# A two-block transformer on eight cores: cross attention by pairs of heads, closing products by column sides, and four gate products moved forward

## The chip, the cores and the metric

The kernel runs on all 8 cores of one Trainium2 chip. The metric is the device time in microseconds of the slowest core, as the median over several executions. The engines are TensorE (PE; PEld is its weight load), VectorE (DVE), ScalarE (ACT), GpSimd (POOL) and SyncE (SP), and SP and POOL start the transfers that matter here.

## The reference, cut to what matters

One sequence of 256 tokens with 1024 channels passes two transformer blocks, all in float32. Of the first block the change touches the cross attention over 256 memory rows (4 heads of 128). Of the second it touches the gated merge of two attention branches, its output product, and the queries of a product-key expert layer (PEER):

```python
# first block
q = (xn @ wq).reshape(b, s, CROSS_HEADS, CROSS_HEAD_DIM)
logits = jnp.einsum('bshd,bmhd->bhsm', q, k).astype(jnp.float32) * (CROSS_HEAD_DIM ** -0.5)
p = jax.nn.softmax(logits, axis=-1)
o = jnp.einsum('bhsm,bmhd->bshd', p, v.astype(jnp.float32)).astype(xn.dtype).reshape(b, s, CROSS_WIDTH)
return o @ wo
...
# second block: ys holds the outputs of the two attention branches
g = jax.nn.sigmoid(merge_logit.astype(jnp.float32)).reshape(B_, S_, N_BRANCH, D_MODEL).astype(h.dtype)
up = jnp.einsum('bsnc,ncd->bsnd', ys, w_branch)
merged = jnp.sum(g * up, axis=2)
return merged @ w_out
...
# expert layer: 8 heads, 16 of 16384 experts each
q = (hf @ wq).reshape(T, PEER_HEADS, 2, PEER_QDIM // 2)
s = jnp.einsum('thpd,hpnd->thpn', q, subkeys).astype(jnp.float32)
s1, i1 = lax.top_k(s[:, :, 0], PEER_TOPK)
s2, i2 = lax.top_k(s[:, :, 1], PEER_TOPK)
...
top_s, pos = lax.top_k(cand, PEER_TOPK)
idx = jnp.take_along_axis(cand_idx, pos, axis=-1)
...
act = jax.nn.gelu(jnp.einsum('cd,chkd->chk', x_c, u[idx_c]).astype(jnp.float32), approximate=False)
out = jnp.einsum('chk,chkd->cd', (w_c * act), v[idx_c])
```

## The kernel before

**The work.** Every core computes the first block for all 256 tokens, and from the second block's keys and values on only what its own 32 tokens need. Weights of the first part are split into a high and a low half and each product is made of three matmuls (mm3, lines 694, 697, 698). The products of a core's own 32 rows are unsplit: the 32 rows are the stationary tile (128x32), and the four column quarters of a 128x1024 weight chunk go to the four strips of 32 partitions of one bank, as 128x256 products (own_chunk, line 892; shown as L896). So 32 rows by 1024 columns stand as 128 partitions by 256 columns.

**The stream.** All weights are one stream of 192 pieces of 128x1024 (512 KB each). The first 132 are split ones: SP loads a piece into one of four raw buffers, ACT rounds its high half (L1526) and DVE makes the remainder (L2047). The last 60 are the own ones. They go to places in SBUF that a plan fixes ahead of time (second_layer at line 123 and landings at line 140): each place says after which own product or which split piece it is free, and SP issues the load when that has come (load_unsplit, line 646), behind the split pieces in its queue. The own products in order: 8 of the query, 4 gate products (merge), 4 of the compression (cw1), 12 gate products, 8 of the two branches, 8 of the output weight, and 16 of the expert queries (pq), 8 for each half of the query columns.

**The banks.** PE writes into a ring of four PSUM banks and four accumulators. jobs() (line 231) lists all bank uses in order: job n may be started once the consumer of job n - 4 has counted up its semaphore. Each engine's program is written out by hand in its own order; an engine waits on semaphores only, so an instruction that waits holds all that stand behind it.

**Cross attention.** Four units (ATT2): tile 0 heads 0 and 1, tile 0 heads 2 and 3, then tile 1 alike. A unit is score (L973), scaling and maximum on DVE (L2084, L2091), exponents on ACT (L1570), four transposes (turn, L993; copied at L1583), and the weighted values (pv, L1022), which DVE multiplies into place (L2107). The query weights come in two slots: cq 0 gives heads 0 and 1, for which ACT makes two copies (L1496), cq 1 gives heads 2 and 3 into a ring bank, copied whole (L1562). Only the first unit's score is made between the two halves of slot cq 1. The outputs are turned by tile (tile_to_T, L952) and split by ACT (L1558) and DVE (L2035). The closing product (proj_acc, L836 on) takes four pieces for tile 0 and then the same for tile 1. Behind each tile come squares (L1485), root, scaling with the gain (L2070), and the new x, which is transposed for the feed forward network (tile_T, L733).

**Gate products.** merges(first, last) (line 909) makes them between the products of the second block's keys and values; two stand ahead of the transposes of the two query rows (L1276), the others further behind, as fillers for exponents.

**Closing.** After the last attention unit PE makes branch 0, the transposes of the second attended rows, branch 1; DVE multiplies both with the gates (L2561); the sum is transposed by PE (mT, L1369) and copied by DVE (L2562); output product; DVE adds x (L2565); quarters_T (L1236) transposes, DVE applies the gain (L2461); first expert query; ACT copies it scaled (L1874); transposes; ACT copies them (L1876); 16 small products with the sub-keys give the list scores (L1411). Expert rows for the later dot products follow (L1399), and then the second query and its list. DVE finds the 16 best of two lists of 128, then of their 256 sums (sixteen: L2585 to L2595), and makes the indices (L2618 to L2634). Each step handles all 256 columns at once and is one semaphore count.

**Experts.** POOL waits for the last query product, as six of the seven gather buffers lie over the weight buffers, and for the indices (routes), and then gathers 32 blocks, each of 128 rows of 8 KB (L1940), into seven buffers in turn; from the eighth on each waits for a product of the earlier expert to be done (expert_used, L1455).

## Time and profile before

| What | Value |
|---|---|
| Median of 3 runs | 645.63 us (645.41 to 646.57) |
| The profiled execution's own time | 644.2 us |
| Its span, core 3 (all cores) | 642.4 us (637.4 to 642.4) |
| Busy share of the span: PE, PEld, DVE, ACT, POOL | 89%, 73%, 66%, 50%, 6% |
| Moved by DMA | 145.27 MB, 226 GB/s on average |

The table is of the profiled execution but for its first line. A span runs from the first to the last instruction of a core; the execution's own time lies 1.8 us above it. The busy shares are averages over stages with different limits, and matmuls are pipelined, so a busy PE is not PE at its peak. In the rows shown later, a line has its start or stretch in us, its duration, engine, line of the kernel, operation, output and inputs by the program's names, the size and the number of instructions, and in brackets how long the engine was idle before and what released it.

### The profile page before, as it was taken

How to read it: one execution, taken by the hardware profiler on the slowest of the kernel's cores; microseconds unless marked ns; L12 is line 12 of the kernel's file. 1: busy time of each engine (PE TensorE's matmuls, PEld its weight loads, DVE VectorE, ACT ScalarE, POOL GpSimd, SP SyncE). 2: the span in 40 equal slices, each digit the busy share in tenths (PEclk: the TensorE clock that was granted, in tenths of full speed). 3: DMA queues.
4: the chain of work that ended last, by engine and by line, in shares of the span. 5: the costliest groups of instructions: out<-in, count | busy, mean ns of one | idle time of the engine just before them, and what ended most of it. 6: DMA issues, size and time to landing. Idle time of an engine off the chain costs nothing.

```text
span 642.4 us, 10995 instructions; the slowest of 8 cores (637.4 to 642.4 us)
## 1 busy us (share of the span) xinstructions
PE 571.5 (89%) x4270; PEld 470.4 (73%) x4270; DVE 425.4 (66%) x797; ACT 321.2 (50%) x582; POOL 38.9 (6%) x53
## 2 busy tenths in 40 slices
PE   2999999999997999999999999999999871977774
PEld 2989998998886789999999888888787530222221
DVE  3888678896586488988888754486743259533343
ACT  4877441685486577556655643386333511211112
POOL 1000000000000000000000000000000004332220
PEclk9999999999999999999999999999999995555555
DMA  8956658234534166977766678539859967999994
GB/s 230 299 170 197 201 194 227 67 123 140 195 103 162 34 191 238 311 275 266 267 229 197 193 244 289 192 102 313 275 171 295 330 221 228 340 345 333 345 345 167
DMA packets 36560, 145.27 MB, mean 226 GB/s; under 512 B 4120, under 2 KB 5528, under 8 KB 32284
## 3 DMA queue, kind: packets, MB, share of 16 engines
q1 hardware_dynamic: 29072, 105.40, 49.9%
q0 software_dynamic: 4752, 33.56, 15.3%
q10 hardware_dynamic: 2684, 5.61, 3.1%
q8 instruction: 34, 0.56, 0.3%
q14 instruction: 18, 0.15, 0.1%
HBM read 144.41 MB, written 1.19 MB: 227 GB/s over the span
## 4 chain that ended last, share of the span: by engine, by line
PE 64%; DVE 15%; DMA 13%; issue 4%; ACT 3%; DVEq 0%; ACTq 0%; POOLq 0%
PE ring L694 11%; PE ring L697 10%; PE ring L698 10%; DMA sb_experts<-experts,sb_area 10%; PE acc L694 6%; PE acc L698 6%; PE acc L697 6%; PE acc L896 3%; DMA sb_raw<-wstream 2%; PE ring L1455 1%; DVE sb_halves L2047 1%; PE acc L1435 1%; PE ring L1022 1%; DVE sb_XL L2003 1%; DMA sb_area<-x 1%
## 5 line engine op out<-in xcount | busy, mean ns | idle before, releaser
L1526 ACT ACTIVATE sb_halves<-sb_raw 128x1024 fp32r<-128x1024 f32 x132 | 137.0, 1059 | 105.3 <-PE ring L694 61.1
L2047 DVE TENSOR_TENSOR sb_halves<-sb_raw,sb_halves 128x1024 fp32r<-128x1024 f32 x132 | 157.4, 1223 | 42.8 <-ACT sb_halves L1526 40.9
L694 PE MATMUL ring<-sb_XH,sb_halves 128*128 128x256 f32 x544 | 155.4, 286 | 1.8 <-DVE sb_halves L2047 1.7
L697 PE MATMUL ring<-sb_XL,sb_halves 128*128 128x256 f32 x544 | 153.9, 283 | 0.0
L698 PE MATMUL ring<-sb_XH,sb_halves 128*128 128x256 f32 x544 | 153.8, 283 | 0.0
L694 PEld LDWEIGHTS ring<-sb_XH,sb_halves 128*128 128x128 f32 x544 | 104.3, 192 | 4.8 <-issue 4.6
L697 PEld LDWEIGHTS ring<-sb_XL,sb_halves 128*128 128x128 f32 x544 | 104.3, 192 | 0.0
L698 PEld LDWEIGHTS ring<-sb_XH,sb_halves 128*128 128x128 f32 x544 | 104.3, 192 | 0.0
L1435 PE MATMUL acc<-sb_xrows,sb_row_hot 64*128 64x512 f32 x64 | 38.5, 704 | 34.8 <-DVE sb_area L2653 31.4
L2653 DVE SCALAR_TENSOR_TENSOR sb_area<-sb_experts,acc 128x1024 f32<-128x1024 f32 x28 | 34.1, 1221 | 44.5 <-DMA sb_experts<-experts,sb_area 41.6
L1435 PEld LDWEIGHTS acc<-sb_xrows,sb_row_hot 64*128 64x128 f32 x64 | 16.1, 308 | 61.0 <-DVE sb_area L2653 41.3
L1891 ACT ACTIVATE sb_area<-sb_area 128x1 f32<-128x1 f32 x32 | 6.5, 202 | 71.7 <-DVE sb_area L2653 71.7
L694 PE MATMUL acc<-sb_halves,sb_hidh 128*128 128x512 f32 x88 | 34.9, 396 | 0.0
L697 PE MATMUL acc<-sb_halves,sb_hidh 128*128 128x512 f32 x88 | 34.8, 396 | 0.0
L698 PE MATMUL acc<-sb_halves,sb_hidl 128*128 128x512 f32 x88 | 34.8, 395 | 0.0
L694 PE MATMUL ring<-sb_halves,sb_XH 128*128 128x256 f32 x112 | 32.8, 293 | 0.2 <-DVE sb_area L2519 0.2
L1455 PE MATMUL ring<-sb_experts,sb_area 128*32 128x256 f32 x224 | 30.2, 634 | 3.0 <-ACT sb_area L1892 3.0
L694 PE MATMUL acc<-sb_halves,sb_XH 128*128 128x512 f32 (+1 forms) x80 | 30.9, 387 | 1.2 <-DVE sb_XL L2035 1.2
L697 PE MATMUL ring<-sb_halves,sb_XH 128*128 128x256 f32 x112 | 31.7, 283 | 0.0
L698 PE MATMUL ring<-sb_halves,sb_XL 128*128 128x256 f32 x112 | 31.6, 282 | 0.0
L1940 POOL DMA_INDIRECT sb_experts<-experts,sb_area x27 | 25.4, 942 | 77.4 <-PE ring L1455 48.1
L698 PE MATMUL acc<-sb_halves,sb_XL 128*128 128x512 f32 (+1 forms) x80 | 29.6, 369 | 0.0
(429 smaller groups left out, 971.7 us busy)
## 6 DMA issues: line engine op xcount, KB each, us to landing
sb_raw<-wstream SPq DMA_DIRECT2D x132, 512.0 KB, 5.1
sb_area<-wstream SPq DMA_DIRECT2D x46, 512.0 KB, 6.6
sb_whole<-wstream SPq DMA_DIRECT2D x14, 512.0 KB, 7.8
sb_area<-gains ACTq DMA_DIRECT2D x3, 512.0 KB, 4.9
sb_area<-mem SPq DMA_DIRECT2D x1, 1024.0 KB, 15.1
sb_area<-consts SPq DMA_DIRECT2D x1, 1024.0 KB, 8.3
relvec<-relrow ACTq DMA_DIRECT2D x1, 1024.0 KB
sb_keys<-keys ACTq DMA_DIRECT2D x1, 1024.0 KB, 11.0
```

Of the source, the lines that this page charges most:

```text
L694: ins = mm(out, w[0], x[0], start=first, stop=False)
L697: mm(out, w[0], x[1], start=False, stop=False)
L698: return mm(out, w[1], x[0], start=False, stop=last)
L896: ins = mm(out[n * TO:(n + 1) * TO, 0:QC], X[:, c // 2, c % 2, :], w[:, n * QC:(n + 1) * QC], start=c == 0, stop=c == last)
L1022: ins = mm(b[:, i * d:(i + 1) * d], attT[0:k, u % 2, (i * nk + j) * P:(i * nk + j + 1) * P], v, start=j == 0, stop=j == nk - 1)
L1435: ins = mm(acc[:, t % 2, h, :], row_hot[0:2 * TO, t % NPAIR, :], xrows[0:2 * TO, h * 512:(h + 1) * 512], start=True, stop=True)
L1455: ins = mm(ring[n * TO:(n + 1) * TO, 0, 0:QC], coef[:, t * TO:(t + 1) * TO], experts[t % NUV][:, at:at + QC], start=t == 0, stop=t == TO - 1)
L1526: A(hi[:, r, :], raw[:, r, :], ACT.Copy).then_inc(S("hi_ready"), 1)
L1891: link(A(gel[:, t:t + 1], act_sum[:, t:t + 1], ACT.Gelu))
L1940: G.indirect_dma_start(experts[t % NUV], None, a["experts"], bass.IndirectOffsetOnAxis(idx[:, t:t + 1], 0)).then_inc(S(f"gathered{t % NUV} ...
L2047: tt(lo[:, r, :], raw[:, r, :], hi[:, r, :].bitcast(F32), ALU.subtract).then_inc(S("lo_ready"), 1)
L2653: stt(out=product[:, t % 2, :], in0=experts[t % NUV][:, 0:DM], scalar=1.0, in1=accf[:, t % 2, :], op0=ALU.mult, op1=ALU.mult, accum_out=ac ...
```

## The change

There are four parts. **Cross attention** goes by pairs of heads: the units of heads 0 and 1 of both tiles come first. The second query slot is projected into an accumulator, and the scores and transposes of heads 0 and 1 stand between its products. The outputs are transposed for each pair of heads (both tiles at once), and the closing product goes by groups of two pieces, tile 0 and tile 1 in turn. **Gate products**: the four products of chunks 4 to 7 move from behind to directly ahead of the query rows' transposes, all later ones stand one place earlier, and the order of the pieces in the stream follows. **Closing**: branch 1, the output product and the first query are made as two sides of 128 columns, each side in a ring bank of its own, and the steps between them (gates, transposes, addition, gain, copies, list scores) go side by side; the rows of the output weight and the query weight are laid out so that a side supplies whole chunks. The second attended rows are transposed ahead of branch 0. The second query is made whole, after the first list's scores and the expert rows; before, its first product stood ahead of the first list. DVE takes the first eight of each side's list by itself. **Gathers**: POOL waits for each buffer for the products that read the pieces in it, and the buffers are taken in another order.

The diff, cut to its core:

```diff
--- before.py
+++ after.py
...
-    s += [("merge", i) for i in range(2)]
+    s += [("merge", i) for i in range(4)]
     s += [("cw1", j) for j in range(2)]
-    s += [("merge", i) for i in range(2, 8)]
+    s += [("merge", i) for i in range(4, 8)]
...
-    for k in (FV, FV + 2):
-        order += some(2) + [("s", k), ("s", k + 1)] + some(2)
+    order += some(4)
+    order += some(2) + [("s", FV), ("s", FV + 1)] + some(2)
+    order += [("s", FV + 2), ("s", FV + 3)] + some(2)
...
+EXPERT_SLOTS = (1, 4, 2, 3, 5, 0)
+NEXT_TO_LAST = 6
+
+
+def slot_clear(n):
+
+
+    slot = EXPERT_SLOTS[:NUV - 2] + (NEXT_TO_LAST,) + EXPERT_SLOTS[NUV - 2:]
+    return max(q - NSPLIT + 1 for q in range(NSPLIT, NPIECE) if LANDS[q][0] // 2 == slot[n])
...
-        return [(kind, t, [2 * i, 2 * i + 1], 256) for t in range(2) for i in range(2)]
+        return [(kind, t, [2 * i, 2 * i + 1], 256) for i in range(2) for t in range(2)]
...
-        experts = [sb(f"experts{r}", at + r * 2 * DM, 2 * DM) for r in range(NUV - 1)]
+
+        experts = [sb(f"experts{r}", at + r * 2 * DM, 2 * DM) for r in EXPERT_SLOTS]
...
-        experts.append(area[:, further_at:further_at + 2 * DM])
+        experts.insert(NUV - 2, area[:, further_at:further_at + 2 * DM])
...
+                n = 2 if use == 2 else 4
+                groups = [[c] for c in range(single)] + [list(range(c, c + n)) for c in range(single, last, n)]
...
+            def first_heads(u):
+                score(u)
+            pe.wait_ge(S("acc_free"), NT)
+            proj_T(("cq", 1), ("cq", 1), X2, None,
+                   {(0, 0): lambda: first_heads(c0), (0, 3): lambda: first_heads(c0 + 1), (1, 1): lambda: turn(c0),
+                    (1, 4): lambda: turn(c0 + 1)})
+            pv(c0)
+            pv(c0 + 1)
+            score(c0 + 2)
+            score(c0 + 3)
+            pe.wait_ge(S("att_out"), c0 + 2)
+            rows_to_T(("coT", 0), oc, 0)
+            turn(c0 + 2)
+                if t == 0 and c % 2 == 0:
+                    pe.wait_ge(S("coT_ready"), c // 2 + 1)
+            def later_heads():
+                pv(c0 + 2)
+                turn(c0 + 3)
+            def later_heads_T():
+                pe.wait_ge(S("att_out"), c0 + len(ATT2))
+                rows_to_T(("coT", 1), oc, 2)
+                     {(0, 1): later_heads, (1, 0): lambda: pv(c0 + 3), (1, 1): later_heads_T, (1, 3): lambda: tile_T(3, 0)})
...
-            merges(2, 4)
+            merges(2, 8)
...
-                merges(4, 6)
...
-            merges(6, 8)
+            merges(8, 10)
...
-                merges(8, 10)
+                merges(10, 12)
...
-            merges(10, 11, True)
+            merges(12, 13, True)
             turn(SLC)
-            merges(11, 12)
+            merges(13, 14)
             turn(WIN)
-            merges(12, 13)
+            merges(14, 15)
             pv(SLC)
             pv(WIN)
-            merges(13, 16)
+            merges(15, 16)
...
+            def side_part(b, X, w, side, c, last):
+                for n in range(NQ):
+                    ins = mm(b[n * TO:(n + 1) * TO, 0:P], X, w[:, n * QC + side * P:n * QC + (side + 1) * P],
+                             start=c == 0, stop=c == last)
+                return ins
+            def both_sides(name, key, X, first, last, owed=False):
+                b = [bank((name, side)) for side in range(2)]
+                for c in range(first, last):
+                    w = own_piece(key, c)
+                    ins = side_part(b[0], X(c), w, 0, c, KC - 1)
+                    if owed and c == first:
+                        ins.then_inc(S("own_used"), 1)
+                    side_part(b[1], X(c), w, 1, c, KC - 1).then_inc(S("own_used"), 1)
+            def side_by_side(name, key, X, first, last):
+                b = [bank((name, side)) for side in range(2)]
+                w = {}
+                for side in range(2):
+                    for c in range(first, last):
+                        if side == 0:
+                            w[c] = own_piece(key, c)
+                        ins = side_part(b[side], X(c), w[c], side, c, last - 1)
+                        if side and c < last - 1:
+                            ins.then_inc(S("own_used"), 1)
+                    done(ins, (name, side))
+            attended_T(1, on)
+            pe.wait_ge(S("ysT_ready"), 2)
+            side_by_side("branched", ("branch", 2), lambda c: ysT[:, 2 + c // 2, c % 2, :], 0, 4)
+            for side in range(2):
+                b = bank(("mT", side))
+                for br in range(2):
+                    pe.wait_ge(S("merged"), 2 + side if br else 1)
+                    ins = mm(b[:, 0:P], mg[:, br, side * P:(side + 1) * P], ident, start=br == 0, stop=br == 1)
+                    if side == br == 0:
+                        ins.then_inc(S("own_used"), 1)
+                done(ins, ("mT", side))
...
+            both_sides("mixed", ("wout", 0), lambda c: gT[:, c % NQ, c // NQ, :], 0, NQ)
+            pe.wait_ge(S("mT_ready"), 2)
+            side_by_side("mixed", ("wout", 0), lambda c: gT[:, c % NQ, c // NQ, :], NQ, KC)
+            def side_T(name, src, side):
+                done(nc.tensor.transpose(bank(name)[:, 0:P], src[:, side * P:(side + 1) * P], ident), name)
+            for side in range(2):
+                pe.wait_ge(S("xo_added"), side + 1)
+                side_T(("xT2", side), xo, side)
...
+            both_sides("query", ("pq", 0), u_chunk, 0, 2, owed=True)
             done(squares_sum(bank(("ssum",)), 1), ("ssum",))
+            both_sides("query", ("pq", 0), u_chunk, 2, NQ)
+            pe.wait_ge(S("u_ready"), 2)
+            side_by_side("query", ("pq", 0), u_chunk, NQ, KC)
             pe.wait_ge(S("ld_own_then_keys"), 32)
+            for side in range(2):
+                pe.wait_ge(S("pq_rows"), side + 1)
+                side_T(("pqT", 0, side), pqr[:, 0], side)
+            for side in range(2):
+                pe.wait_ge(S("pq_turned"), side + 1)
+                done(scores(bank(("ps", 0, side))[:, 0:NKEY], side), ("ps", 0, side))
             expert_rows()
+            later_query(0, KC)
...
+            exponents(c0)
+            exponents(c0 + 1)
+            turned_weights(c0)
+            turned_weights(c0 + 1)
+            act.wait_ge(S("first_done"), 3)
+            link(A(cqT[:, 2:4, :], acc[:, 1, 0, :].rearrange("p (k t) -> p k t", k=2), ACT.Copy), "cq_copied")
+            take(("co", 1), 0)
+            exponents(c0 + 2)
+            turned(("coT", 0), 0)
+            turned_weights(c0 + 2)
+            exponents(c0 + 3)
+            turned_weights(c0 + 3)
+            turned(("coT", 1), 2)
...
-            through(pool, ("pq", 7), 1)
...
+                if t < NUV:
+                    pool.wait_ge(S("own_used"), slot_clear(t))
...
+            scaled_scores(c0)
+            scaled_scores(c0 + 1)
+            feed(("cq", 1))
+            weighted(c0)
+            weighted(c0 + 1)
+            scaled_scores(c0 + 2)
+            scaled_scores(c0 + 3)
+            rest_turned(("coT", 0), 0, "coT_ready")
+            take(("co", 1), 0)
+            weighted(c0 + 2)
+            weighted(c0 + 3)
+            rest_turned(("coT", 1), 2, "coT_ready")
...
+            dve.wait_ge(S("merge_sigmoid"), 2)
+            sides = [slice(side * P, (side + 1) * P) for side in range(2)]
+            for side, at in enumerate(sides):
+                link(tt(mg[:, 1, at], mg[:, 1, at], got(dve, ("branched", side))[:, 0:P], ALU.mult), "merged")
+            for side in range(2):
+                b = got(dve, ("mT", side))[:, 0:P].rearrange("p (q t) -> p q t", q=NQ)
+                link(V.tensor_copy(gT[:, :, side, :], b), "mT_ready")
+            for side, at in enumerate(sides):
+                link(tt(xo[:, at], xo[:, at], got(dve, ("mixed", side))[:, 0:P], ALU.add), "xo_added")
+            gain_u = C("g_ffn2", 0, KC).rearrange("p (q h) -> p q h", h=2)
+            for side in range(2):
+                b = got(dve, ("xT2", side))[:, 0:P].rearrange("p (q t) -> p q t", q=NQ)
+                link(tt(uT[:, :, side, :], b, gain_u[:, :, side].unsqueeze(2).to_broadcast([P, NQ, TO]), ALU.mult), "u_ready")
             dve.wait_ge(S("rms_u"), 1)
+            link(V.reciprocal(rstd_u, rms_u), "xe_ready")
...
+        by_side = np.concatenate([span(P * (2 * q + side), P) for side in range(2) for q in range(NQ)])
-            return two_chunks(f["w_out_2"][0], i)
+            return two_chunks(f["w_out_2"][0][by_side], i)
-        return two_chunks(f["peer_wq_2"][0][:, lists], i % 4)
+        return two_chunks(f["peer_wq_2"][0][by_side][:, lists], i % 4)
```

## Rows read from the trace of the kernel before

**Rows 1.** Page, part 4: the chain that ended last, by engine.

```profile
PE 64%; DVE 15%; DMA 13%; issue 4%; ACT 3%; DVEq 0%; ACTq 0%; POOLq 0%
```

**Rows 2.** Windows view, core 3: us, each engine's busy (count), PE clock, DMA share, GB/s.

```profile
240.00:400.00 160.00, 160.00 (x1164) 151.75 (x1163) 124.47 (x190) 91.42 (x126) 0.00 (x0) 1.00 0.74 252
460.00:480.00 20.00, 18.70 (x194) 16.45 (x194) 12.43 (x22) 9.00 (x17) 1.04 (x2) 1.00 0.45 157
480.00:525.00 45.00, 40.83 (x477) 27.23 (x479) 14.79 (x57) 18.01 (x47) 0.96 (x1) 1.00 0.96 315
500.96:520.33 19.37, 16.32 (x257) 9.11 (x257) 3.67 (x12) 6.79 (x18) 0.96 (x1) 1.00 1.00 319
525.00:534.00 9.00, 4.46 (x49) 2.15 (x38) 8.38 (x32) 2.36 (x4) 2.54 (x3) 0.85 0.03 5
534.00:634.00 100.00, 66.49 (x301) 20.90 (x300) 47.52 (x102) 16.42 (x62) 28.52 (x31) 0.50 0.98 336
```

**Rows 3.** Timeline of POOL, 526 to 552: start, us, instruction, idle before and releaser.

```profile
530.92 1.08 POOL L1940 DMA_INDIRECT sb_experts<-experts,sb_area  x1 [27.95 <-DVE sb_area L2632]
...
549.21 0.94 POOL L1940 DMA_INDIRECT sb_experts<-experts,sb_area  x1 [9.96 <-PE ring L1455]
```

**Rows 4.** Timeline of DVE, 499 to 532.

```profile
501.61 0.29 DVE L2129 TENSOR_TENSOR sb_area<-sb_area 128x128 f32<-128x128 f32 x1
...
520.64 0.50 DVE L2585 MAX8 sb_area<-ring 128x8 f32<-128x128 f32 x2 [4.01 <-PE ring L1411]
...
529.83 0.17 DVE L2632 TENSOR_TENSOR sb_area<-sb_area 128x16 uint32<-128x16 f32 x1
```

**Rows 5.** Timeline of PE, 190 to 226: the cross attention.

```profile
191.88 0.28 PE L694 MATMUL ring<-sb_XH,sb_halves 128*128 128x256 f32 x1
...
194.76 1.02 PE L973 MATMUL ring<-sb_area 128*128 128x256 f32 x4
195.43 0.47 PE L694 MATMUL ring<-sb_XH,sb_halves 128*128 128x256 f32 x1
...
208.82 0.63 PE L993 MATMUL ring<-sb_fixc,sb_area 128*128 128x128 f32 x4 [1.06 <-ACT sb_area L1570]
209.29 0.60 PE L952 MATMUL ring<-sb_fixc,sb_area 128*128 128x128 f32 x4
...
211.73 0.47 PE L694 MATMUL acc<-sb_halves,sb_XH 128*128 128x512 f32 x1 [0.95 <-DVE sb_XL L2035]
...
214.54 1.05 PE L1022 MATMUL ring<-sb_area 128*128 128x128 f32 x8
215.35 0.48 PE L694 MATMUL acc<-sb_halves,sb_XH 128*128 128x512 f32 x1
...
224.69 0.48 PE L694 MATMUL acc<-sb_halves,sb_XH 128*128 128x512 f32 x1
```

**Rows 6.** Timelines of ACT, then of DVE, 190 to 226.

```profile
192.14 0.39 ACT L1496 ACTIVATE sb_area<-acc 128x256 f32<-128x256 f32 x1 [0.32 <-PE acc L756]
...
219.61 0.60 ACT L1485 ACTIVATE sb_area<-acc 128x512 f32<-128x512 f32 x1
...
206.02 0.75 DVE L2084 TENSOR_SCALAR sb_area<-ring,sb_small 128x512 f32<-128x512 f32 x1 [0.43 <-PE ring L973]
...
222.27 1.54 DVE L2070 SCALAR_TENSOR_TENSOR sb_area<-sb_area,sb_small 128x512 f32<-128x512 f32 x2
```

**Rows 7.** Timeline of PE, 458 to 470: the query rows' transposes.

```profile
461.11 0.33 PE L1276 MATMUL ring<-sb_fixc,sb_area 128*128 128x128 f32 x1 [0.97 <-DVE sb_area L2517]
```

**Rows 8.** Timeline of PE, 499 to 532: the closing products and the lists.

```profile
500.96 2.37 PE L896 MATMUL acc<-sb_area 128*32 128x256 f32 x40
...
519.86 0.65 PE L1411 MATMUL ring<-sb_keys,sb_area 128*32 128x128 f32 x16 [0.53 <-ACT sb_area L1876]
520.33 1.67 PE L1399 MATMUL ring<-sb_area,sb_fixc 128*32 128x256 f32 x7
...
524.38 0.64 PE L896 MATMUL acc<-sb_area 128*32 128x256 f32 x8 [0.86 <-DMA sb_area<-wstream]
```

More of the change, by code:

```diff
@@ L1026, in attention @@
             def attention(units, u0):
-                steps = len(units) + (2 if units is ATT1 else 1 if units is ATT2 else 0)
-                for i in range(steps):
-                    if i < len(units) and not (units is ATT2 and i == 0):
+                for i in range(len(units) + 2):
+                    if i < len(units):
                         score(u0 + i)
@@ L1428, in spread_row @@
+            quarters_T(("pqT", 1), pqr[:, 1, :])
+            pe.wait_ge(S("pq_turned"), 3)
+            b = bank(("ps", 1))
+            for i in range(2):
+                ins = scores(b[:, i * NKEY:(i + 1) * NKEY], 2 + i)
+            done(ins, ("ps", 1))
             def spread_row(t):
                 if t < 2:
-                    pe.wait_ge(S("pq_rows"), 2)
+                    pe.wait_ge(S("pq_rows"), 3)
                 else:
@@ L1894, in _ @@
             root_ready()
-            act.wait_ge(S("xo_added"), 2)
+            act.wait_ge(S("xo_added"), 3)
             squares(2)
@@ L2579, in _, with eight @@
             topu, bestu, partu = topi.bitcast(U32), besti.bitcast(U32), part.bitcast(U32)
-            def sixteen(values, places, lists, n, source=None, sem="dve_step"):
-                source = lists if source is None else source
+            def eight(values, places, lists, n, source, sem="dve_step"):
                 for k in range(n):
@@ L2590, in sixteen, with next_eight @@
                 link(ins, sem)
+            def next_eight(values, places, lists, n):
                 for k in range(n):
```

206 lines of the change are left out of this document (82 added, 124 removed).

## The prediction

> **What bounds the kernel now.** I read the chain that ended last first [rows 1]: TensorE (PE) holds 64% of the span, and DMA 13%, most of it expert rows at the end. Then the stretches [rows 2], where one sees three regimes. From 240 to 400 us PE is busy all the time, so what is saved ahead of it passes through whole. From 480 to 525 the DMA engines are 0.96 busy with own weight pieces (315 GB/s) while PE is busy 40.8 of 45 us. From 525 to 534 DMA stands nearly idle (0.03), and from 534 to 634 it is 0.98 busy with expert rows: 100 us in which PE is busy two thirds at a granted clock of 0.50, so DMA alone paces them. The hole at 525 to 534 shows that neither weights nor bandwidth hold the gathers back. POOL's first gather starts at 530.92 [rows 3], right behind the addition that makes the first list's indices (529.83 and 0.17, so 530.00); the list's first MAX8 starts at 520.64 [rows 4]. So the end is 111.5 us behind the first gather (642.4 - 530.9), and the change is worth what it takes off the time of that gather.
>
> Does the end really follow the gather? Seven gathers are in flight, and the eighth waits for the first expert's product, 18.3 us behind the first gather [rows 3]. One gather is 128 x 8 KB = 1.05 MB, 3.1 us at 336 GB/s, so seven last 22 us: DMA has about 4 us in hand, and what its start-up adds, before a slow VectorE (DVE) or PE would starve it. I count no gain and no loss behind the first gather.
>
> **The change, part by part.**
>
> *Cross attention.* Before, PE waits here for a copy, for exponents (1.06 at 208.82 is one such wait) and for the turned outputs (0.95 at 211.73) [rows 5]. Now heads 0 and 1, which need slot 0 only, go between the products of slot 1. I walk PE. Steps, from one row's start to the next one's [rows 5]: a score pair 0.67 (194.76 to 195.43; where two stand together I take 0.86, an estimate between this and the pair's duration of 1.02), four transposes 0.44 to 0.47 (208.82 to 209.29), eight instructions of weighted values 0.81 and 0.09 for the change to another product behind them, 0.90 (214.54 to 215.35), two products of the closing weight for one tile 2.81 (211.73 to 214.54), so 1.36 each and 0.09 for the change, one slot 1 step 0.12 (24 from 191.88 to 194.76) and 0.19 more after a foreign one (its duration is 0.47 there).
> The first score now stands ahead of slot 1 and waits for the copy that ends at 192.53 [rows 6]: PE goes on at 192.67 and not at 191.88, a new wait of 0.8. Two scores 1.34, two turns 0.87, 48 steps 5.76 and four returns 0.76 lead to 201.4; two weighted products to 203.2, under which the slot 1 copy is hidden; two scores and the first transposes to 205.4. There it waits again: from the start of a scaling (206.02, [rows 6]) to the turn behind its exponents (208.82) passed 2.8 us, and DVE comes to the third scaling at 204.3, behind two weighted outputs. So the third turn begins at 207.1, a wait of 1.7, and the remainder of the first outputs lets the closing product begin at 208.5, a wait of 1.0. Before it began at 211.73 [rows 5]. But two weighted products, a turn, the second tile's first two products and the second transposes have moved in ahead of tile 0's end: 8.5 us to 217.0, a wait of 0.24, and 2.8 more, so tile 0's sums are done at 220.0 where they were done at 218.8.
> This is what is late next: between that point and the transposes of the new x stand only 2.0 us of products where 4.8 stood. The chain of squares, root, scaling and addition took from 219.61 to 223.81 [rows 6], and ScalarE (ACT) had started it late behind a table load, so it runs at the same time as before. PE therefore waits some 0.9 us for x, and the last product starts at 224.3 and not at 224.69 [rows 5]. The stage gives 0.4. Bounds: if the walk is 1 us too short at tile 0's end, it loses 0.6, and with a second such slip 1.4; if the squares could start 1 us sooner, it gains 1.4.
>
> *Gate products.* Work is only moved. Four products (chunks 4 to 7) now stand ahead of the transposes of the query rows, where PE waited 0.97 for DVE [rows 7]; at 0.43 each they cover it. A short wait for the window keys stays, because DVE's copy of these same transposes is itself 0.4 to 0.7 later. Later slots get two products each as before, so the covers of the exponents stay. Gain 1.0 (bounds 0.7 and 1.2). SP's queue: the places of pieces 12 to 15 come free at about 461 to 462, not at 466 to 474, and the compress pieces' places 9 us sooner, so six loads go out by 468, in a stretch where DMA is 0.45 busy [rows 2]; SP still stands behind a DVE remainder at 466 and then behind the second half of the fv slot near 480, and from there the stream is full as before. I cost this at nothing: the last piece lands near 525 either way.
>
> *Closing.* An own product (four tiles of 128x256, 8 instructions) takes 0.43: five in 2.37 with a tail of 0.2 [rows 8]. The half-width form stands in the list scores: 16 instructions of 128x128 take 0.46 from 519.86 to 520.33 [rows 8], 0.23 for 8. So 20 products (branch 1, output, first query) become 40 halves at nearly the same sum, plus 0.3 in all. The Trainium skill, page "TensorEngine Tiling (Array Packing)", section "Instruction Overhead", puts a fixed cost of some 60 cycles on each matmul and speaks against this; by it, as an estimate, a half would be 188 cycles against 316 for a whole, two halves 1.19 of a whole, and 20 products of 0.43 us 1.6 us longer; the row does not show that cost. What the sides buy is that DVE's or ACT's work on one side stands beside PE's on the other. Before, from 500.96 to 520.33, PE was idle 3.05 of 19.37 us [rows 2], all of it in hand-overs: the attended rows, the merged copy, x, u and the query rows twice (0.53 before the list scores, [rows 8]); a pass on the second engine stands alone in each.
> The walk, with the gate gain taken: attention's last product ends at 500.96 - 1.0 + 0.87 (two more gate products stand ahead of it) = 500.8, its rows are ready 0.94 later (501.90 against 500.96, [rows 4, 8]), and as one gate product remains, PE idles a new 0.5 to 501.75. Transposes 0.24, branch 0 1.73, branch 1 in sides 1.73, merge of both sides 0.9 with the multiply and copy of side 0 hidden: output products from 506.5 to 510.0 (3.46). Side 1's addition, its transposes and the gain of side 0: 1.0. First query with the sum of squares 3.8 to 514.8; copy of side 1, transposes, second copy and scores, the first MAX8 at 516.1 against 520.64. One product of the second query has also left this path (0.43). The lists take their 9.4 as before: indices at 525.5, gather at 526.4 instead of 530.9. Gate and closing together 4.5, so the closing is 3.5 (bounds 2.3, if each of some ten hand-overs costs 0.12 more, and 4.3).
>
> *POOL and DVE behind it.* POOL no longer waits for the last query product but, gather by gather, for the pieces in its own slot. The seventh slot's last piece is the last of all, used near 525.5, and POOL comes to it 7 us behind its first gather: nothing. The second list's scores are ready at about 528, DVE is free at 527.4: DVE is late by under a microsecond, out of the 4 in hand.
>
> *Sum.* 0.4 + 1.0 + 3.5 = 4.9 us off the profiled execution's 644.2 us (span 642.4 and 1.8 around it). The median of the runs, 645.6, stands 1.4 above it; I take the 4.9 off the median: **640.7**.
>
> **Rivals.**
> (a) *Cross attention gives back.* The walk there holds six new orders; if tile 0's sums come 1 to 2.5 us later than I have it, the stage loses 0.6 to 2.1 and the time is 641.7 to 643.2. For it: two exponents chains have less between them than before. Against: 3.2 us of start in hand at the closing product.
> (b) *The stream bounds the first list.* PE waited 0.86 for the next to last piece at 524.38 [rows 8]; seven pieces of 1.66 us sooner, near 512.7, landed the one that the first query needs last. PE wanted it near 517.8 and now wants it near 513. If the stream does not move and a landing is a microsecond late, the gain is 3.9: 641.7; two more and it is 643.7.
> (c) *Slower: the granted clock falls inside the closing.* Some 12 us of PE products lie on the path from 502 to 516. At 1.2 GHz each takes twice as long; if more than 4.9 us of them fall into that, that is, if it falls before about 511, the kernel is slower than before, by up to 7 us (652.7). For it: it does fall, between 525 and 534 (mean 0.85, [rows 2]). Against: it was granted 1.00 all through 480 to 525 with the same waits and more [rows 2], and fell in a stretch where PE was busy 4.5 of 9 us. It may now fall near 520, as the second query's products wait for landings, but that delays only the second list.
> (d) *A half costs as much as a whole.* If a matmul with half the columns took no less time, 0.43 per half, 20 products more would stand on the path: 8.6 us, 649.3 with the 4.9 taken off. It decides from 0.34 per half; the row has 0.23 [rows 8]. The Trainium skill's section "Instruction Overhead" (page "TensorEngine Tiling (Array Packing)") points this way; by its figure the time would be 642.3.
> (e) *No gain:* the change moves the gather but DVE's second list starves the DMA later. It needs over 4 us of delay; the time is then 645.
>
> **Numbers.** Forecast 0.58, (a) 0.14, (b) 0.14, (c) 0.05, (d) 0.02, (e) and other mishaps 0.07. The bounds of the three terms added, -1.4, 0.7 and 2.3 and on the other side 1.4, 1.2 and 4.3, give gains of 1.6 to 6.9, 644.0 to 638.7; this takes in (a) and (b). A measurement can tell about 0.2%, 1.3 us, from no change. Faster 0.84, same 0.10, slower 0.06.
>
> **What would show it.** Right: closing product of cross attention near 208.5, a wait of about 0.9 for x ahead of the transposes near 222, the end of the stage 0.4 sooner; no wait at the second query row transpose; the first list's MAX8 some 4.9 before 520.6, the first gather near 526.0, and the same 111.5 us behind it. Wrong: PE waits on DMA in the first query, half products above 0.3 us, a clock below 1.00 before the first list, or a hole in DMA behind the first gathers.

## The result and the profile after

The changed kernel takes 650.34 us (median of 4, 649.86 to 651.40), the kernel before 645.74: a ratio of 1.0074, 95% interval 1.0061 to 1.0087. It is slower by 4.6 us where 4.9 us less were forecast. The profiled execution took 651.4 us; its slowest core is core 4, with a span of 649.6 us.

The chain that ended last, by engine (it answers to [rows 1]), has a point more of "issue", time in which an engine waited for nothing that the profile shows:

```profile
PE 64%; DVE 14%; DMA 14%; issue 5%; ACT 3%; SPq 1%; DVEq 0%; ACTq 0%; POOLq 0%
```

POOL's first and eighth gather, and on DVE the first list's MAX8 and the addition that makes its indices (they answer to [rows 3, 4]):

```profile
537.08 1.08 POOL L2034 DMA_INDIRECT sb_experts<-experts,sb_area  x1 [35.92 <-DVE sb_area L2740]
...
555.50 0.93 POOL L2034 DMA_INDIRECT sb_experts<-experts,sb_area  x1 [9.37 <-PE ring L1544]
```

```profile
526.56 0.30 DVE L2682 MAX8 sb_area<-ring 128x8 f32<-128x128 f32 x1 [7.46 <-PE ring L1487]
...
536.03 0.17 DVE L2740 TENSOR_TENSOR sb_area<-sb_area 128x16 uint32<-128x16 f32 x1
```

The end still follows the first gather, 112.5 us behind it (649.6 - 537.08; 111.5 before). The loss lies ahead of it: MAX8 comes at 526.6 and not at 520.6. The windows of core 4 (columns as in [rows 2]) show where:

```profile
240.00:400.00 160.00, 160.00 (x1159) 151.56 (x1159) 125.03 (x190) 92.31 (x126) 0.00 (x0) 1.00 0.77 251
460.00:480.00 20.00, 19.87 (x204) 17.92 (x196) 11.58 (x17) 9.62 (x19) 0.16 (x1) 1.00 0.62 209
480.00:503.50 23.50, 22.87 (x255) 17.15 (x258) 8.39 (x29) 13.15 (x36) 0.96 (x1) 1.00 0.94 290
503.95:506.08 2.13, 0.00 (x1) 0.00 (x1) 0.00 (x0) 0.98 (x2) 0.00 (x0) 1.00 0.90 304
506.08:512.38 6.30, 6.30 (x125) 5.44 (x125) 1.15 (x4) 0.00 (x0) 0.00 (x0) 0.73 1.01 337
512.38:514.97 2.59, 0.00 (x1) 0.00 (x0) 0.01 (x1) 0.00 (x0) 0.00 (x0) 1.00 1.01 351
514.97:520.05 5.08, 4.88 (x124) 3.83 (x124) 1.52 (x5) 0.83 (x4) 0.00 (x0) 1.00 1.01 339
520.05:523.46 3.41, 0.00 (x1) 0.00 (x0) 0.00 (x0) 0.31 (x1) 0.00 (x0) 1.00 0.59 233
523.46:537.00 13.54, 9.91 (x134) 5.40 (x133) 9.68 (x39) 3.21 (x8) 0.00 (x0) 0.87 0.02 4
537.00:637.00 100.00, 66.05 (x294) 21.39 (x294) 48.28 (x111) 17.16 (x62) 31.46 (x33) 0.50 0.96 319
```

Three times PE stands still, for 2.13, 2.59 and 3.41 us, with no other compute engine holding it up. The timeline of PE on both sides of each stop:

```profile
503.24 0.71 PE L1398 MATMUL ring<-sb_area 128*32 128x128 f32 x17
506.08 0.42 PE L1398 MATMUL ring<-sb_area 128*32 128x128 f32 x7 [2.13 <-issue]
...
511.99 0.39 PE L1398 MATMUL ring<-sb_area 128*32 128x128 f32 x6
514.97 0.49 PE L1398 MATMUL ring<-sb_area 128*32 128x128 f32 x9 [2.59 <-issue]
...
519.66 0.39 PE L1398 MATMUL ring<-sb_whole,sb_area 128*32 128x128 f32 x6
523.46 0.72 PE L1398 MATMUL ring<-sb_whole,sb_area 128*32 128x128 f32 x17 [3.41 <-issue]
```

The stops cut runs of instructions that belong together (17 and 7 of one 24, 6 and 9 among halves of one product), and they name no releaser. The other cores stop at the same instructions: all eight at the first two (the first as short as 0.21 us on core 0), five also at the third; the stops add up to 3.8 to 8.1 us a core. Between two stops the windows count 125 matmuls and 125 weight loads, then 124 and 124, on each of the three cores counted (1, 4, 5). 250 and 248 recorded instructions, with waits that are not recorded, look like a fixed number: 256. The DMA queues of the page name the candidate, and the DMA view of three stretches (506.10 to 511.60, 511.60 to 513.50, 513.50 to 514.97) shows when it moved (queue and kind, packets, MB, share of 16 engines):

```profile
q8 instruction: 35, 0.57, 0.4%
```

```profile
q1 hardware_dynamic: 505, 1.85, 102.0%
q10 hardware_dynamic: 1, 0.00, 0.0%
...
q8 instruction: 1, 0.02, 5.8%
...
q1 hardware_dynamic: 153, 0.54, 101.5%
```

Queue 8 carries instructions in packets of 0.57 MB / 35 = 16 KB. In the 5.5 us behind the first stop all packets but one small one were of queue 1, the weights. Then came one packet of queue 8, and PE went on 1.5 us behind the stretch that holds it. The same holds on every core: each of the 21 stops ends 0.8 to 1.6 us behind the end of such a packet. And the packets are PE's. The page counts 35 of them for 4430 matmuls and as many weight loads here, 34 for 4270 of each in the kernel before, and 37 for 4622 of each in a later run (e12), always the sum over 256, rounded up. So PE waited for its own program, which came through engines that were busy with weights. The Trainium skill, page "Runtime: NRT & Kernel Launch", section "Instruction fetch mechanics", says that an engine's instructions come in blocks of 16 KiB, 256 instructions, over a queue of their own, and that crossing a block is mostly hidden. The trace agrees on the size (16 KB, some 250 recorded instructions). On the hiding it agrees for the kernel before, where three such packets come from 500 to 530 us without a stop, and not here, where a crossing costs 2.1 to 3.4 us on this core.

A second price comes with the stops. From 506.08 to 512.38, behind an idle PE, the mean granted clock is 0.73, as part of that stretch ran at the lower of the two levels, 1.2 GHz (0.50 from 507 to 510). 125 matmuls take 6.30 us there; on core 1 the same 125 took 4.77 at 0.99. From the last weighted values to the first list's MAX8 the windows view gives, for core 3 before and for core 4 now:

```profile
500.75:520.64 19.89, 16.84 (x260) 9.46 (x260) 3.84 (x13) 6.99 (x19) 0.96 (x1) 1.00 1.00 320
```

```profile
498.93:526.56 27.63, 18.83 (x394) 14.14 (x394) 4.40 (x16) 7.42 (x21) 0.96 (x1) 0.89 0.84 283
```

Over this stretch the mean clock is 0.86 to 0.93 on the eight cores and 1.00 on all of them before. As an estimate, the missing share of the stretch is what the lower clock costs: 1.7 to 3.4 us a core, beside 3.8 to 8.1 for the stops. Without both the stretch would take 16.1 to 17.2 us on each core.

Cross attention and gate products (they answer to [rows 5, 7]):

```profile
190.03 1.70 PE L778 MATMUL acc<-sb_XL,sb_halves 128*128 128x256 f32 x12 [0.36 <-DVE sb_XL L2097]
...
207.97 0.47 PE L716 MATMUL acc<-sb_halves,sb_XH 128*128 128x512 f32 x1 [0.82 <-DVE sb_XL L2122]
...
222.55 0.63 PE L755 MATMUL ring<-sb_fixc,sb_area 128*128 128x128 f32 x4 [0.91 <-DVE sb_area L2157]
...
460.57 0.44 PE L1311 MATMUL ring<-sb_fixc,sb_area 128*128 128x128 f32 x2
```

The closing product begins at 208.0, PE waits 0.91 for x, and the two query rows' transposes follow each other without the 0.97.

### The profile page after: what moved, and what is told of

It reads as the page before. It is cut to its first block, busy times and chain, and to the rows that moved or that the text cites. A ratio compares the mean times of both kernels' runs of the same rounds, so it can differ in the third digit from the quotient of the medians.

```text
span 649.6 us, 11339 instructions; the slowest of 8 cores (641.5 to 649.6 us)
## 1 busy us (share of the span) xinstructions
PE 574.3 (88%) x4430; PEld 476.8 (73%) x4430; DVE 426.6 (66%) x800; ACT 321.8 (50%) x584; POOL 39.3 (6%) x53
## 4 chain that ended last, share of the span: by engine, by line
PE 64%; DVE 14%; DMA 14%; issue 5%; ACT 3%; SPq 1%; DVEq 0%; ACTq 0%; POOLq 0%
PE ring L716 11%; PE ring L719 10%; PE ring L720 10%; DMA sb_experts<-experts,sb_area 10%; PE acc L716 6%; PE acc L720 6%; PE acc L719 6%; DMA sb_cols<-cols 2%; PE acc L924 2%; PE ring L1398 2%; DMA sb_raw<-wstream 2%; DVE sb_halves L2134 2%; PE ring L1544 1%; PE ring L1043 1%; PE acc L1524 1%
## 5 line engine op out<-in xcount | busy, mean ns | idle before, releaser
L716 PE MATMUL ring<-sb_XH,sb_halves 128*128 128x256 f32 x528 | 150.7, 285 | 2.5 <-DVE sb_halves L2134 2.3
L719 PE MATMUL ring<-sb_XL,sb_halves 128*128 128x256 f32 x528 | 149.4, 283 | 0.0
L720 PE MATMUL ring<-sb_XH,sb_halves 128*128 128x256 f32 x528 | 149.3, 283 | 0.0
L716 PEld LDWEIGHTS ring<-sb_XH,sb_halves 128*128 128x128 f32 x528 | 101.2, 192 | 5.4 <-issue 5.2
L719 PEld LDWEIGHTS ring<-sb_XL,sb_halves 128*128 128x128 f32 x528 | 101.3, 192 | 0.0
L720 PEld LDWEIGHTS ring<-sb_XH,sb_halves 128*128 128x128 f32 x528 | 101.3, 192 | 0.0
L1524 PEld LDWEIGHTS acc<-sb_xrows,sb_row_hot 64*128 64x128 f32 x64 | 16.1, 309 | 63.0 <-DVE sb_area L2761 43.9
```

The source lines that it names most:

```text
L716: ins = mm(out, w[0], x[0], start=first, stop=False)
L719: mm(out, w[0], x[1], start=False, stop=False)
L720: return mm(out, w[1], x[0], start=False, stop=last)
L1524: ins = mm(acc[:, t % 2, h, :], row_hot[0:2 * TO, t % NPAIR, :], xrows[0:2 * TO, h * 512:(h + 1) * 512], start=True, stop=True)
```

## The experiments

Two measures are used beside the time. One is the start of the first list's MAX8, as the median of the eight cores (518.9 before, 523.5 changed). The other is the closing: from the start of the last matmul of weighted values to that MAX8, read on each core. It does not depend on where a core's span begins, and it is 19.9 us on every core of the kernel before and 24.1 to 27.6 in the changed one. Each run's time is compared with the kernel before as measured beside it. My theory was that PE's code, needed faster by the half products, comes too late behind the weights.

**Cross attention and gate products alone (e1).** The parts of the diff that make these two, on the kernel before; for instance

```diff
-            merges(2, 4)
+            merges(2, 8)
```

> The cross attention and the gate products as in the changed kernel, closing and gathers as before. Theory (code blocks): the loss sits in the closing alone, where TensorE stops three times for its own instructions; the two other parts keep the 0.4 and 1.0 us forecast, so the time is about 1.4 us under the kernel before (644.3) and no stop over 2 us stands between 500 and 520 us. Rival (the new orders of the cross attention or the moved loads cost something): 646 or more, with the first list's MAX8 no earlier than before.

643.0 against 644.6 us, ratio 0.9974 (0.9963 to 0.9986), 1.7 us less; MAX8 at 517.2; no stop. The closing takes 19.0 on every core, 0.9 less, as two gate products fewer stand in it. These two parts bring 1.7 where 1.4 were forecast, which the interval does not tell apart. The whole loss, some 6.3 us (517.2 to 523.5), is the closing's.

**Only the halves (e2).** The kernel before, with the 20 products issued in halves into one bank, in the old order:

```diff
+                halved = key in (("branch", 2), ("wout", 0), ("pq", 0))
                 for n in range(NQ):
+                    for s in range(2 if halved else 1):
+                        wide_n = P if halved else QC
+                        ins = mm(out[n * TO:(n + 1) * TO, s * P:s * P + wide_n], X[:, c // 2, c % 2, :],
+                                 w[:, n * QC + s * P:n * QC + s * P + wide_n], start=c == 0 and s == 0,
+                                 stop=c == last and s == (1 if halved else 0))
```

> The kernel before, with only the 20 products of branch 1, output and first query issued as 40 of half the columns, into the same bank and in the same order. Theory (code blocks): 160 more matmuls and as many weight loads in the same 15 us use up blocks of 256 instructions faster than they come in behind the weights: two or three stops of 2 to 4 us with nothing awaited inside these products, first list 5 to 9 us later, 651 to 655 us. Rival (it is the hand-overs by sides, or the semaphores of the new order, that cost the time): the halves cost 0.3 us as the list scores say, 646, and no such stop.

650.5 us, ratio 1.0094 (1.0071 to 1.0116). MAX8 comes 7.2 us later, at 526.1. The timeline of PE on its slowest core:

```profile
512.22 0.27 PE L899 MATMUL acc<-sb_area 128*32 128x128 f32 x1
515.72 0.67 PE L899 MATMUL acc<-sb_area 128*32 128x128 f32 x15 [3.23 <-issue]
...
518.35 1.10 PE L899 MATMUL acc<-sb_area 128*32 128x128 f32 x16 [0.65 <-DVE sb_area L2465]
519.20 1.10 PE L899 MATMUL acc<-sb_whole,sb_area 128*32 128x128 f32 x16
```

A stop of 3.23 us cuts one instruction from the 15 others of its product, and behind it a product of 16 halves takes 0.85 (518.35 to 519.20), twice the 0.43 of a whole one: the lower clock. The closing on this core is 7.2 us longer than before. The two stops (the other one is 0.42, at 506.60) make 3.65 of it, and the mean clock of 0.87 over the 27.1 us an estimated 3.5. On the eight cores the stops add up to 2.0 to 4.2. Twice the instructions for the same arithmetic are enough; no new hand-over is needed.

**Transfers cut by half (e5, e6, e8, e9).** The last 32 own pieces (e5, and e6 on the kernel before), or all own pieces from the third gate product on but the compression's (e8, e9), are loaded by 512 of 1024 columns, and the products of the other columns take the loaded half again. So the output is another one.

```diff
-                sp.dma_start(unsplit(at), a["wstream"][q]).then_inc(S(landed), 16)
+                    sp.dma_start(unsplit(at)[:, 0:PC // 2], a["wstream"][q][:, 0:PC // 2]).then_inc(S(landed), 16)
```

> The changed kernel, where the last 32 own pieces (branches, output, queries) are loaded by half their columns, and the products of the other half's columns take the loaded half instead, so the output differs. Same instructions on every compute engine, half the transfer. Theory (code blocks behind busy transfers): no stop over 1 us between 498 and 520, clock 1.00, and the first list's MAX8 at a median over the cores of about 514 to 515, 4 to 5 us sooner than the 518.9 of before, as forecast. Rival (the sides themselves, their hand-overs or a hidden wait): MAX8 stays near the 523.5 of the changed kernel.

> The kernel before with the same halved loads and the same replacement, as the control. Theory (code blocks): it had no stop in these products and waited for pieces only behind the first list, so its MAX8 stays near 518.9. Rival (the closing was bound by weights after all): MAX8 comes sooner here too, by as much as in the changed kernel.

> The changed kernel with all own pieces from the third gate product on (but the four of the compression) loaded by half, the loaded half used twice, so the output differs: the transfers now leave the engines free well before 500 us. Theory (code blocks behind busy transfers): the two stops that the halved last 32 pieces left (both while transfers were still 0.97 busy) go too, no stop over 0.8 us in the closing on any core, clock 1.00, and the first list's MAX8 at a median of 514 to 515. Rival (stops are part of the sides' order): the stops at the same instructions stay.

> The kernel before with the same halved loads, the control: the first list's MAX8 at the 519 to 520 of the kernel before, within 1 us, as nothing in its closing waits for code or weights ahead of the first list.

Half of this came. The controls keep their closing of 19.9 on each core (MAX8 at 520.0 and 518.7): weights did not bound the kernel before. In the changed kernel the third stop is gone on all eight cores, and the closing falls from a median of 25.3 to 20.4 in both runs. But MAX8 comes at 518.4 and 518.8, not at 514 to 515, and one or two earlier stops stayed, of 0.7 to 3.2 us from one start to the next. What I had not seen is that halved loads still come in a burst: on core 6 of e8 (windows view)

```profile
500.00:505.87 5.87, 5.86 (x178) 5.38 (x167) 1.58 (x6) 2.40 (x5) 0.00 (x0) 1.00 0.96 289
505.87:508.70 2.83, 0.31 (x14) 0.04 (x5) 0.26 (x1) 0.00 (x0) 0.00 (x0) 0.99 0.21 77
508.70:522.00 13.30, 12.95 (x239) 8.91 (x239) 6.20 (x28) 3.23 (x9) 0.00 (x0) 0.87 0.01 2
```

the engines are 0.96 busy up to the stop at 505.87 and idle soon after, and then no stop follows. Two cores with a single short stop and a clock of 1.00 throughout show what the sides are worth: 18.0 with a stop of 1.6 (e5, core 1) and 18.7 with one of 1.8 (e8, core 2), so 16.4 to 16.9 without (with halved transfers).

**Fewer loads in flight (e7, e11).** From the fifth gate product on, SP issues an own piece only when the load two (e7) or three (e11) before it has landed:

```diff
+                if q >= NSPLIT + own(("merge", 4)):
+                    sem, value = issued[-2]
+                    if value == count[sem]:
+                        sp.wait_ge(S(sem), value)
```

> The changed kernel, where SyncE issues an own piece from the fifth gate pair on only when the load issued two before it has landed (three before it where two pieces share a semaphore), so that some two pieces queue in front of a block of code. Theory (code blocks, held up by the depth of the queue): a block begins 1 to 3 us and not 6 us after the last one was entered, the stops shrink to under 1 us each, the clock stays at 1.00 and the time falls to 640 to 643. Rival (code gets only a share of busy engines, however long the queue is): stops stay at 2 to 4 us and the time at 650, or it rises where two pieces don't keep the engines busy. Rival (no code, but a hidden wait of the new order): 650.

> The changed kernel, an own piece issued only when the load issued three before it has landed. With two in flight the stops fell to 1.3 and 0.9 us but the transfers fell to 0.64 to 0.72 busy and PE waited 10 us for a piece. Theory (a block waits behind what is queued): stops between those and the 2.1 to 3.4 of the changed kernel, transfers near 0.9 busy; the time between 645 and 652, under 650 if the weights keep up. Rival (stops don't depend on the depth): stops as in the changed kernel.

With two in flight the time is 655.2 (ratio 1.0155, 1.0141 to 1.0170), with three 646.0 (1.0023, 1.0009 to 1.0037). The timeline of PE with two, on core 4:

```profile
504.63 0.42 PE L1410 MATMUL ring<-sb_area 128*32 128x128 f32 x7 [1.29 <-issue]
...
510.83 0.49 PE L1410 MATMUL ring<-sb_area 128*32 128x128 f32 x9 [0.91 <-issue]
...
524.12 1.08 PE L1410 MATMUL ring<-sb_area 128*32 128x128 f32 x16 [10.31 <-DMA sb_area<-wstream]
```

The stops at the same instructions shrink to 1.29 and 0.91 us on this core (the second is 0 to 2.0 on the eight cores, and 1.7 to 3.9 in the changed kernel), and the third is gone. But now PE waits 10.31 us for a piece, as two in flight keep the engines only 0.68 busy from 495 to 515 (1.00 in the changed kernel). With three (0.93 busy on the slowest core) two or three stops stand in the closing again, 0.7, 2.5 and 0.4 us on that core, and most of the loss is gone. So fewer loads in flight shorten the stops, but trade code for weights. As the engines were less busy too, these two runs do not show that it is the depth of the queue and not the load: the rival by which code gets a share of busy engines, however long the queue is, stays open. My 640 to 643 for two in flight was wrong: I had not counted the landing that SP now waits for.

**Many small matmuls in a quiet stretch (e12).** As e8, and the second query's products in quarters of 64 columns, where no transfers run:

```diff
+                        for s in range(4):
+                            ins = mm(acc[n * TO:(n + 1) * TO, 1, 0, s * 64:(s + 1) * 64], u_chunk(c),
+                                     w[:, n % 2 * QC + s * 64:n % 2 * QC + (s + 1) * 64],
+                                     start=c == 0 and s == 0, stop=c == KC - 1 and s == 3)
```

> The changed kernel with all own pieces halved as in the run before this (the output differs), and the second query's 8 products issued as 32 of a quarter of the columns: 256 matmuls instead of 64, in a stretch (behind 510 us) where the engines carry 0.00 to 0.03. Theory (code blocks wait behind transfers): with nothing in front of them, a block starts 2.4 us after the last was entered and is run 2.5 us later, as the rows of the halved run show, so blocks follow each other in about 5 us and not 8.7; stops of some 1 to 1.5 us, none of 2 or more, and the second query takes 8 to 10 us instead of 3.7. Rival (many small matmuls stop by themselves, whatever the transfers): stops of 2 to 4 us every 256 instructions here too.

```profile
522.66:531.11 8.45, 8.45 (x257) 8.30 (x255) 7.80 (x30) 0.59 (x1) 0.00 (x0) 1.00 0.02 5
```

The windows view of core 6: 257 matmuls and 255 weight loads, two blocks, in 8.45 us, PE busy all of it, DMA at 0.02, and no stop in the second query on any core. I had expected short stops, as I took the pace of e8's blocks for the fastest; two blocks of code came in this stretch, one in each 4.2 us. So a block comes quickly through idle engines, and many small matmuls alone make no stop.

**Whole products, hand-overs by sides (e10).** Branch 1, output and first query are again one 256-column product each time, both sides in one bank; only gate, copy, transposes, addition, gain, query rows and list scores go by sides. Cross attention, gate products and gathers are as in the changed kernel.

```diff
-                    ins = side_part(b[0], X(c), w, 0, c, KC - 1)
...
-                    side_part(b[1], X(c), w, 1, c, KC - 1).then_inc(S("own_used"), 1)
+                    for n in range(NQ):
+                        ins = mm(b[n * TO:(n + 1) * TO, 0:QC], X(c), w[:, n * QC:(n + 1) * QC], start=c == 0,
+                                 stop=c == end - 1)
```

> The changed kernel, where branch 1, output and first query are whole products again, both sides in one bank, and only the hand-overs (gate, copy, transposes, addition, gain, query rows, list scores) go by sides: no matmul more than before. Theory (code blocks): no stop, clock 1.00 up to the first list, and some of the sides' gain kept: MAX8 1 to 2.5 us sooner than the 517.2 of the kernel with cross attention and gate products alone, time 640.5 to 642, faster than both. Rival (the gain came from PE's work on one side beside DVE's on the other alone, and the hand-overs by sides add as many semaphore steps as they hide): MAX8 at 517 or later, time 643.

640.9 us against 644.1: ratio 0.9946 (0.9930 to 0.9961), faster than both kernels. PE has no idle over 0.7 us in the closing, and the clock is 1.00 on every core; the closing takes 17.6 on every core, 1.4 less than in e1, and MAX8 comes at 515.7.

**Some of the sides (e13, e14).** e10 with the first query alone in sides (64 matmuls more), and with branch 1 and the output product in sides (96 more). The functions of the changed kernel stand beside e10's under the names two_sides and side_then_side:

```diff
-            both_sides("query", ("pq", 0), u_chunk, 2, NQ)
+            two_sides("query", ("pq", 0), u_chunk, 2, NQ)
```

> The kernel with whole products and hand-overs by sides (640.9), with the first query alone in sides again: 64 matmuls and 64 weight loads more, half a block, while the engines carry 1.0. Theory (code blocks): the block that the first query now runs out of comes too late: one stop of 1 to 4 us in or right behind the first query on most cores, MAX8 1 to 3 us later than its 515.7, time 642 to 644. Rival (there is half a block in hand): no stop, MAX8 0.3 us sooner by ScalarE's first copy standing beside the other side's products.

> The complement of the run with only the first query in sides: branch 1 and the output product in sides again, the first query whole. 96 matmuls and as many weight loads more, three quarters of a block, from about 501 to 511 us, where the engines carry 1.0 and the gate products' and branch 0's code stands right in front. Theory (code blocks): a first query's half block fitted, three quarters at this earlier place don't: one or two stops of 1 to 4 us in the output product, MAX8 2 to 6 us later than 515.7, time 643 to 648. Rival (only the sum over the whole closing decides, and 96 is still under it): no stop, 640 to 641.

e13: 641.0 us, ratio 0.9942 (0.9921 to 0.9963). On seven cores no stop stands ahead of the first list and the closing takes 17.15; on core 6 PE stops once, for 0.42 us in the first query, 1.5 us behind the end of a packet of code, and the closing takes 17.8. My expectation of a stop of 1 to 4 us on most cores missed: there was half a block in hand at that place, though barely, and the sides of the query bring 0.5 in the closing, which the total does not show. e14: 649.0 us against 646.1, ratio 1.0043 (1.0027 to 1.0059), closing 21.0 to 25.3, two stops on each core. On its slowest, by the timeline of PE:

```profile
508.27 0.42 PE L1423 MATMUL ring<-sb_area 128*32 128x128 f32 x7 [1.30 <-issue]
...
516.38 0.80 PE L1423 MATMUL ring<-sb_area 128*32 128x128 f32 x9 [3.35 <-issue]
```

These are the two places of the changed kernel. The 96 matmuls more, in two banks and not in one, are what separates this run from e10.

## Why the prediction was wrong

**The step that failed** is the cost of the half products: "So 20 products (branch 1, output, first query) become 40 halves at nearly the same sum, plus 0.3 in all." The arithmetic held: 8 instructions of a half take 0.22 (the list scores' row said 0.23, and e13's query in halves cost no time). What I left out is that 40 halves are 160 matmuls and 160 weight loads more, and that PE must be sent each of them through the same engines that I had noted as 0.96 busy. The windows in [rows 2] held the sum: 257 matmuls and 257 weight loads from 500.96 to 520.33 are a block of 256 each 9.6 us. The changed kernel has 394 of each in its closing, and in the 15.3 us of the walk that is a block each 5.0 us. Behind the weights the blocks came each 7.7 to 9.2 us, from the end of one stop to the next on the eight cores. e2 shows the cost of this term alone: 6 us, in stops and in the lower clock behind them, where the prediction has 0.3.

**The size.** MAX8 was forecast 15.3 us behind the end of attention (500.8 to 516.1); on core 4 the closing took 27.6. The stops add 8.13 us of it and the lower clock some 3.0 (a mean of 0.89 over the 27.63 us), half of that between 506.08 and 512.38 (6.30 against 4.77) and half behind the third stop. Without both, 16.5 are left. By e5 and e8 the sides shorten the closing by 2.1 to 2.6 (16.4 to 16.9 against e1's 19.0), about the lower bound of my 2.3 to 4.3, and not by 3.5. That the walk had too few hand-over costs is likely, but no run here shows it.

**Cross attention** went as walked. The three waits ahead of the closing product are 0.74, 1.54 and 0.82 (walked 0.8, 1.7 and 1.0; the profile puts the first down to a DVE remainder and not to ACT's copy), and the wait for x is 0.91 (0.9). From the projection's last row (190.03, and 190.34 before) to the last product's start it is 33.7 us (to 223.72), against 34.4 before: 0.7 less where 0.4 were forecast. **Gate products**: the 0.97 is gone. Together 1.7 in e1, forecast 1.4. **The stream**: I had the last piece near 525 either way. The windows show the engines at 0.59 from 520.05 to 523.46 and at 0.02 from then on, so it ended earlier, and no wait for a piece stood ahead of the first list; rival (b) was not needed. **Behind the gather** the end moved by 0.4 us as the median over the cores (111.0 before, 111.4), so it did follow the gather.

**The rivals.** (c) came true as to the clock: it did fall inside the closing. But I had given it 0.05 for want of a cause, since PE had no long wait there. In the changed kernel and in e2, which have the stops, the clock fell inside the closing on all eight cores; in the kernel before, e1, e10 and e13 it fell there on none. With its 1.7 to 3.4 us it would not have eaten the forecast gain of 4.9 by itself. (d) named the right edit, with a price per matmul that the rows deny: two halves take 0.44, a whole 0.43. At 64 columns a floor does show: e12's 257 matmuls in 8.45 us are 33 ns each, no less than the 27 of 128 columns (8 in 0.22). The Trainium skill's section "Instruction Overhead" (page "TensorEngine Tiling (Array Packing)"), which I had weighed there, puts some 60 cycles on each matmul; by it, as an estimate, the halves would be 1.6 us longer, and at 128 columns no run shows it. No rival had a limit on how fast code arrives, although the page of the kernel before listed queue 8. The order in which I read the profile was the reason: I looked at what each engine did and at what the queues of data did, and treated instructions as free.

## What to carry to other kernels

Ahead of splitting matmuls for overlap, count the instructions that the split adds in its stretch, and look at how busy the DMA engines are there: some 250 recorded PE instructions (125 matmuls with their loads) need one more 16 KB transfer, and behind a full weight queue blocks here came only every 8 to 9 us. A closing that needed one each 9.7 us (e10, 466 recorded instructions in 17.62 us) had no stop for code. Split the hand-over (copies, adds, transposes) and keep the products whole: that kept 1.4 us of the gain without a matmul more. A pause marked "issue" that cuts a run of like instructions at the same place on every core is a sign to look for code.

## What the runs showed of the hardware that was not expected

- Through engines at 1.00 and 0.84 (means over the two stretches), nearly all of it weights, PE's blocks of code followed each other at 8.9 and 8.5 us (506.08, 514.97, 523.46); through engines at 0.02, two blocks were run in 8.45 us without a stop.
- With two pieces in flight the same two stops on core 4 were 1.29 and 0.91 us and not 2.13 and 2.59, but with the transfers less busy (0.68 against 1.00 from 495 to 515), so that depth of the queue and load are not told apart.
- A stop of 2.1 us with PE idle was followed by a mean granted clock of 0.73 for the next 6.3 us (0.50, the lower level, from 507 to 510); the stop of 2.6 us by one of 1.00 for the next 5.1. On core 6 of e5 a stop of 2.8 us was followed by 1.00 up to the first list too. I don't know what makes the difference.
- Matmuls of a 128x32 tile took 54 ns with 256 columns (8 in 0.43 us), 27 with 128 (8 in 0.22) and 33 with 64 (257 in 8.45): halving the columns once cost nothing, and halving them again made them no shorter.
